# Stick-breaking attention: later key blocks added up by VectorE before the suffix matmuls

**Trace summary.** How to read it: one execution, slowest core, us unless ns; L and a number is a source line. 1 busy time by engine, 2 the same in 40 slices (tenths; PEclk the granted TensorE clock), 3 DMA queues, 4 the chain that set the end, 5 groups by cost and what they waited for, 6 DMA issues and landing times.

```text
span 1875.4 us, 29435 instructions
## 1 busy us (share of the span) xinstructions
PE 1841.6 (98%) x11817; PEld 1647.8 (88%) x11817; DVE 1426.8 (76%) x1309; ACT 912.5 (49%) x1110; POOL 503.8 (27%) x379
## 2 busy tenths in 40 slices
PE   6999999999999999999999999999999999999998
PEld 6999988887789999888999998888888889999886
DVE  7898876589888879755889885654777688899753
ACT  6444543355275445444554453434655475455442
POOL 3344402200023443001344410221333223443021
PEclk8999999999999999999999999999999999999999
DMA  8788642232277786436778742222111277886321
GB/s 226 181 196 192 159 138 90 74 95 68 79 154 183 182 200 157 135 90 146 181 175 194 187 139 91 89 90 68 46 45 45 68 159 173 202 192 173 114 90 45
DMA packets 228251, 248.84 MB, mean 133 GB/s; under 512 B 7781, under 2 KB 196273, under 8 KB 227649
## 3 DMA queue, kind: packets, MB, share of 16 engines
q1 hardware_dynamic: 179232, 195.58, 34.0%
q0 software_dynamic: 48816, 51.98, 18.0%
q10 hardware_dynamic: 112, 0.03, 0.0%
HBM read 241.27 MB, written 2.10 MB: 130 GB/s over the span
## 4 chain that ended last, share of the span: by engine, by line
PE 78%; DVE 10%; ACT 4%; issue 3%; POOL 2%; DMA 2%; DVEq 0%; ACTq 0%; POOLq 0%
PE ps L604 34%; PE ps L400 13%; PE ps L401 13%; PE ps L402 13%; DVE w_lo L1541 3%; DVE y L1834 2%; DMA stage<-in_w_ffn_gate_dram 2%; PE ps L934 2%; POOL chain L2164 1%; PE ps L913 1%; PE ps L919 1%; ACT w_hi L1074 1%; DVE w_lo L1512 1%; PE ps L566 1%; ACT w_hi L1036 1%
## 5 line engine op out<-in xcount | busy, mean ns | idle before, releaser
L1541 DVE TENSOR_TENSOR w_lo<-stage,w_hi 128x1024 fp32r<-128x1024 f32 x264 | 435.5, 1662 | 19.4 <-ACT w_hi L1074 17.9
L604 PE MATMUL ps<-xs_hi,w_hi 128*128 128x256 f32 x2464 | 340.7, 280 | 10.7 <-ACT w_hi L1074 9.1
L604 PE MATMUL ps<-xs_lo,w_hi 128*128 128x256 f32 x2464 | 338.6, 279 | 2.6 <-DVE xs_lo L1752 1.9
L604 PE MATMUL ps<-xs_hi,w_lo 128*128 128x256 f32 x2464 | 338.7, 279 | 0.5 <-DVE w_lo L1541 0.2
L604 PEld LDWEIGHTS ps<-xs_hi,w_hi 128*128 128x128 f32 x2464 | 309.2, 189 | 13.5 <-issue 12.9
L604 PEld LDWEIGHTS ps<-xs_lo,w_hi 128*128 128x128 f32 x2464 | 308.8, 189 | 3.6 <-DVE xs_lo L1752 2.5
L604 PEld LDWEIGHTS ps<-xs_hi,w_lo 128*128 128x128 f32 x2464 | 308.6, 189 | 1.6 <-DVE w_lo L1541 1.5
L400 PE MATMUL ps<-xs_hi,w_hi 128*128 128x512 f32 x704 | 278.7, 396 | 0.7 <-issue 0.4
L401 PE MATMUL ps<-xs_lo,w_hi 128*128 128x512 f32 x704 | 278.2, 395 | 0.0
L402 PE MATMUL ps<-xs_hi,w_lo 128*128 128x512 f32 x704 | 278.2, 395 | 0.0
L1074 ACT ACTIVATE w_hi<-stage 128x1024 fp32r<-128x1024 f32 x176 | 181.3, 1055 | 161.5 <-DMA stage<-in_w_ffn_gate_dram 113.3
(11 more groups left out here) (240 smaller groups left out, 2705.0 us busy)
## 6 DMA issues: line engine op xcount, KB each, us to landing
stage<-in_w_ffn_up_dram SPq DMA_DIRECT2D x88, 512.0 KB, 4.1
stage<-in_w_ffn_gate_dram SPq DMA_DIRECT2D x88, 512.0 KB, 5.9
stage<-in_w_ffn_down_dram SPq DMA_DIRECT2D x88, 512.0 KB, 3.8
chain<-in_w_ffn_gate_dram POOLq DMA_DIRECT2D x47, 512.0 KB, 7.6
stage<-in_w_ffn_gate_dram POOLq DMA_DIRECT2D x44, 512.0 KB, 8.5
chain<-in_w_ffn_up_dram SPq DMA_DIRECT2D x43, 512.0 KB, 7.2
stage<-in_w_qkv_dram SPq DMA_DIRECT2D x24, 512.0 KB, 4.7
stage<-in_w_in_ab_dram SPq DMA_DIRECT2D x16, 512.0 KB, 4.6
```

Source lines behind the costliest of these rows:

```text
L604: mm = pe.matmul(ps[:, bank + BANK_OF[item], t * HS:(t + 1) * HS], w[:, slot, (2 * k + t) * P:(2 * k + t + 1) * P], xs[:, PART_OF[item], k ...
L1541: dve.tensor_tensor(w_lo[:, slot, :], src, w_hi[:, slot, :].bitcast(F32), ALU.subtract).then_inc(item_lo_made, 1)
```

**Timings so far.**

| | before |
|---|---|
| median of 3 runs | 1883.11 us (1882.21 to 1883.39) |
| the profiled execution | 1877.12 us, span 1875.4 us |
| TensorE matmul busy | 1841.6 us (98%) |
| VectorE busy | 1426.8 us (76%) |
| ScalarE busy | 912.5 us (49%) |
| GpSimd busy | 503.8 us (27%) |
| granted TensorE clock, mean | 0.995 |

**Computes.**

```python
def step(carry, xs):                      # blocks of keys, last block first
    log_rem, acc = carry
    z = einsum("bhtd,bhsd->bhts", qf, kblk) * scale
    mask = (kj * Q_BLOCK + pos[None, :]) < (qi * Q_BLOCK + pos[:, None])
    log_keep = where(mask, -softplus(z), 0.0)
    suffix = cumsum(log_keep, axis=3, reverse=True) - log_keep
    log_a = log_sigmoid(z) + suffix + log_rem[..., None]
    a = where(mask, exp(log_a), 0.0)
    acc = acc + einsum("bhts,bhsd->bhtd", a, vblk)
    return (log_rem + sum(log_keep, axis=-1), acc)
```

**Patch.** Two elementwise additions on VectorE make, in place in `keep`, the sum of each block with all blocks after it (block 2 takes block 3, then block 1 takes block 2), after `keep_hi` and `keep_lo` were made from the unsummed values. The 768 columns of blocks 1 to 3 are then split into `later_hi` and `later_lo`, which have buffers of their own. For each half three matmuls with -1 follow, one from each summed block, in place of six; they stand behind the triangular matmuls of both halves. ScalarE's Abs of the next head waits for `later_lo` where it waited for `keep_lo`. To make room, `o_att` has two slots in place of eight, with a wait before one is written again.

```diff
--- before.py
+++ after.py
@@ -186,7 +186,9 @@
             keep = sb("keep", [P, SCORES], scope=att_scope)
             keep_hi = sb("keep_hi", [P, SCORES], F32R, att_scope)
             keep_lo = sb("keep_lo", [P, SCORES], F32R, att_scope)
-            o_att = sb("o_att", [P, DT, S], scope=att_scope)
+            later_hi = sb("later_hi", [P, SCORES - KEY_OFF[1]], F32R, att_scope)
+            later_lo = sb("later_lo", [P, SCORES - KEY_OFF[1]], F32R, att_scope)
+            o_att = sb("o_att", [P, 2, S], scope=att_scope)
             v_hi = sb("v_hi", [P, TT, D], F32R, att_scope)
             v_lo = sb("v_lo", [P, TT, D], F32R, att_scope)
         mixer_scope.close()
@@ -301,6 +303,9 @@
         keep_masked = sem("keep_masked")
         keep_hi_made = sem("keep_hi_made")
         keep_lo_made = sem("keep_lo_made")
+        later_added = sem("later_added")
+        later_hi_made = sem("later_hi_made")
+        later_lo_made = sem("later_lo_made")
         suffix_summed = sem("suffix_summed")
         prob_made = sem("prob_made")
         prob_masked = sem("prob_masked")
@@ -912,13 +917,13 @@
                     for b, cols in ((0, KEY_COLS[0]), (1, KEY_COLS[1] + KEY_COLS[3]), (2, KEY_COLS[2])):
                         pe.matmul(zcols(h, b, cols=cols), neg_tri[:, :], part[:, KEY_OFF[b]:KEY_OFF[b] + cols],
                                   start=False, stop=False, skip_group_check=True)
-
-                    for b in range(TT):
-                        for later in range(b + 1, TT):
-                            off = KEY_OFF[later]
-                            mm = pe.matmul(zcols(h, b, later - b), neg_ones[:, :],
-                                           part[:, off:off + KEY_COLS[later]],
-                                           start=False, stop=False, skip_group_check=True)
+                for part, made in ((later_hi, later_hi_made), (later_lo, later_lo_made)):
+
+                    pe.wait_ge(made, h + 1)
+                    for b in range(TT - 1):
+                        at = KEY_OFF[b + 1] - KEY_OFF[1]
+                        mm = pe.matmul(zcols(h, b, 1), neg_ones[:, :], part[:, at:at + KEY_COLS[b + 1]],
+                                       start=False, stop=False, skip_group_check=True)
                 mm.then_inc(suffix_summed, 1)
 
             def attend(h):
@@ -1442,7 +1447,7 @@
             def split_out(j):
 
                 act.wait_ge(o_copied, 2 * j + 2)
-                act.activation(v_hi[:, :, j * P:(j + 1) * P], o_att[:, j, :].rearrange("p (t c) -> p t c", t=TT),
+                act.activation(v_hi[:, :, j * P:(j + 1) * P], o_att[:, j % 2, :].rearrange("p (t c) -> p t c", t=TT),
                                ACT.Copy).then_inc(o_hi_made, 1)
 
             split_proj(0)
@@ -1460,7 +1465,7 @@
                 if h < HEADS:
                     act.wait_ge(scores_summed, h + 1)
                     if h >= 1:
-                        act.wait_ge(keep_lo_made, h)
+                        act.wait_ge(later_lo_made, h)
                     step(act.activation(keep[:, :], zall(h), ACT.Abs))
                     step(act.activation(keep[:, :], keep[:, :], ACT.Exp, scale=-1.0))
                     act.activation(keep[:, :], keep[:, :], ACT.Ln, bias=1.0).then_inc(log1p_made, 1)
@@ -1474,7 +1479,9 @@
                 if h >= 2:
                     act.wait_ge(att_summed, h - 1)
                     r = slice(DH * (h % 2), DH * (h % 2) + DH)
-                    act.activation(o_att[r, (h - 2) // 2, :], ps[r, 7, :], ACT.Copy).then_inc(o_copied, 1)
+                    if h >= 6:
+                        act.wait_ge(o_lo_made, (h - 2) // 2 - 1)
+                    act.activation(o_att[r, (h - 2) // 2 % 2, :], ps[r, 7, :], ACT.Copy).then_inc(o_copied, 1)
                 if h >= 3 and h % 2:
                     split_out((h - 3) // 2)
                 if h % 2 and h <= 13:
@@ -2016,10 +2023,22 @@
                 at = 3 * (h % 2) * 512
                 return ps[:, :, :].rearrange("p a c -> p (a c)")[:, at:at + SCORES]
 
+            def add_later(h):
+
+                for n, b in enumerate((2, 1)):
+                    more, of = KEY_OFF[b + 1], slice(KEY_OFF[b] + P, KEY_OFF[b] + KEY_COLS[b])
+                    dve.tensor_tensor(keep[:, of], keep[:, of], keep[:, more:more + KEY_COLS[b + 1]],
+                                      ALU.add).then_inc(later_added, 1)
+                    dve.wait_ge(later_added, 2 * h + n + 1)
+                dve.tensor_copy(later_hi[:, :], keep[:, KEY_OFF[1]:SCORES]).then_inc(later_hi_made, 1)
+                dve.wait_ge(later_hi_made, h + 1)
+                dve.tensor_tensor(later_lo[:, :], keep[:, KEY_OFF[1]:SCORES], later_hi[:, :].bitcast(F32),
+                                  ALU.subtract).then_inc(later_lo_made, 1)
+
             def split_out(j):
                 dve.wait_ge(o_hi_made, j + 1)
                 cols = slice(j * P, (j + 1) * P)
-                dve.tensor_tensor(v_lo[:, :, cols], o_att[:, j, :].rearrange("p (t c) -> p t c", t=TT),
+                dve.tensor_tensor(v_lo[:, :, cols], o_att[:, j % 2, :].rearrange("p (t c) -> p t c", t=TT),
                                   v_hi[:, :, cols].bitcast(F32), ALU.subtract).then_inc(o_lo_made, 1)
 
             def add_part(q):
@@ -2061,6 +2080,8 @@
                     dve.wait_ge(keep_hi_made, h + 1)
                     dve.tensor_tensor(keep_lo[:, :], keep[:, :], keep_hi[:, :].bitcast(F32),
                                       ALU.subtract).then_inc(keep_lo_made, 1)
+                    dve.wait_ge(keep_lo_made, h + 1)
+                    add_later(h)
                 if 13 <= h < HEADS:
                     add_part(2 * (h - 13) + 1)
                 if 1 <= h <= HEADS:
```

**Forecast.** TensorE bounds the steady heads before; with the passes VectorE's loop makes TensorE wait. Delays of 5.5 us in first heads, 2.5 in steady, some 6 in last, less 1 for loose coupling, were summed as +14 us: 1896 us, range 1887 to 1903.

**Effect.** The kernel now needs 0.81% more time.

| | before | after |
|---|---|---|
| median | 1881.91 us (1877.34 to 1883.39, 6 runs) | 1897.49 us (1888.18 to 1902.62, 6 runs) |
| ratio, with 95% interval | 1 | 1.0081 (1.0052 to 1.011) |
| profiled execution | 1877.12 us, span 1875.4 us | 1888.18 us, span 1886.3 us |

The account below looks back on a forecast made before the run.

Parts of the forecast that it names:

- TensorE set the period before: Steady heads: TensorE gives 12.42 us between keep passes, VectorE waiting 3.54 and 0.76 us for ScalarE in alternate heads.
- The price of the passes: VectorE, each head: adds 0.29 and 0.43 us, narrow cast 0.56, subtraction 0.96; with gaps 2.3 us.
- they stand in a loop: VectorE's loop: ScalarE's next Abs waits for the new passes, so two heads take 25.3 us against 24.84 before.
- The sum by parts: Whole kernel: delays in first, steady and last heads, less 1 us, together +14 us, giving 1896 us.
- 5.5 us in the first heads: First heads, where ScalarE already waited for keep_lo twice: VectorE's stream delayed by 5.5 us.
- 2.5 in the steady ones: Steady heads: VectorE's stream delayed by 2.5 us, as TensorE starts to wait.
- loose coupling: Whole sum: 1 us taken off the added time because the engines are loosely coupled.
- the reason given for the last heads: Last heads: additions to the residual stand behind the new VectorE passes, some 6 us more.
- this coupling: Head 13: TensorE and VectorE already wait for each other over the output projection (3.16 us), so VectorE's delay reaches TensorE whole.
- The strongest way to the other side: VectorE's run-ahead of 3 us absorbs the passes, TensorE keeps its saving: 1875 us; chance of faster by over 0.2%: 0.08.

**Why the prediction was right, and which step missed.**

**The direction and the size were right: 1896 us said, range 1887 to 1903, 1897.49 us measured, ratio 1.0081 (1.0052 to 1.011).** The main cause is VectorE's four new passes per head, on the last of which ScalarE's next Abs waits. With them alone, the six matmuls per half left as they were, the kernel took 1.0085 of the time before (1.0065 to 1.0105), as much as with the whole change; with the three matmuls alone it took 0.9967 (0.9953 to 0.9982). The exchange gives TensorE 6 to 7 us and costs VectorE's loop 16.

**TensorE set the period before, with room on VectorE for less than the passes need.** The prediction read this from a keep pass every 12.42 us with waits of 3.54 and 0.76 us for ScalarE. It held. Two steady heads took 24.84 us before, 23.5 with the three matmuls alone, and 25.23 with the change; forecast were 23.6 and 25.3. The critical chain in these heads went from TensorE alone to VectorE, ScalarE and GpSimd alone.

**The price of the passes, 2.3 us a head, was right.** They took 0.30, 0.44, 0.57 and 0.97 us in the chain, with gaps of 0.02 us. The forecast came from two row lengths, 0.69 us at 512 columns and 1.49 at 1280, for the passes with two tensors, and from 0.84 us at 1280 for the cast. The Trainium skill, "VectorE: DVE Perf Modes", in the section on the TRN2 errata, has (N+151)/0.96 ns for an fp32 addition of two tensors of N columns. An estimate from it for the subtraction at 768 columns is 957 ns. The trace agrees, with 0.96 us in VectorE's timeline.

**That they stand in a loop, not in a queue with slack, was right.** `keep` has one buffer, and ScalarE's next Abs waits for the last new pass. With a second buffer for `keep` and the same passes, two heads took 24.1 us, the first three heads 32.2 in place of 36.4, and the kernel 1.0033 (1.0014 to 1.0052) of before. So 8.6 of the 14.5 us that the heads lost come back with that buffer, and the nine steady heads then even took 2.1 us less than before. In the first heads part of what it gave may be a wait that the kernel before had too, since its Abs waited for `keep_lo` there.

**The sum by parts came out near.** Forecast were 5.5 us in the first heads, 2.5 in the steady ones and 6 in the last, 14 together, less 1 for loose coupling; the traces have 5.3 up to head 3, 2.6 from there to head 12 and 6.6 from head 12 to the end of the heads, together 14.5. The 5.5 us were given for two heads in which ScalarE waited for `keep_lo` already, and two times 2.3 us are only 4.6. In the traces the first head grew by 2.35 us, the whole price, the second by 1.9 and the third by 1.1, so that the term came out near in part by luck.

**The step that missed is the reason given for the last heads.** The prediction laid their 6 us mostly to the additions to the residual, which stand behind the new passes in VectorE's queue. With one of the two additions in each head moved ahead, the heads from 12 to the end took 62.6 us against 61.7, no gain: TensorE's waits moved on to the tiles of the other ones, 2.0 and 2.9 us. The larger share lay in one place. At head 13 TensorE's first output tile waits for the scaling of the last projection, which stood behind the four passes and the prob split: a wait of 4.8 us where before it was 0.4. After it the granted clock was 0.50 (1.2 GHz), and twelve matmuls ran in about 4.9 us in place of 2.9. With that one scaling moved ahead of the passes and the prob split, and all additions left behind the passes, the wait was 0.16 us and these heads took 56.8 us, 4.9 less, against 55.1 before. That leaves 1.7 us for the additions and all else, or 3.7 us against the 53.1 that these heads took with the three matmuls alone. The prediction named this coupling but put no price of its own on it, and had no slow clock in its sum. It took a wait of 3.16 us at head 13 for one of both engines, where it is VectorE's wait for TensorE and TensorE's own was 0.43 us. That its size for these heads came out near is luck, a too high price for the additions in place of both. How much of the 4.9 us is the wait and how much the clock follows only from the trace (about 2 us by the clock), since no run took one without the other. In the time of the whole kernel this gain was not seen clearly (1.0072, 1.0041 to 1.0103).

**The strongest way to the other side did not come.** It was that the 3 us by which VectorE ran ahead of TensorE would absorb the passes. Run-ahead is spent once, and here it was never there to spend. In the kernel before, the suffix matmuls of the first head began 1.5 us before the end of `keep_lo`, those of the third 1.25 us after it, and only from the fourth head on 2.4 to 2.9 us after it. With the change VectorE's loop was slower than TensorE in every pair of heads, by 25.2 against 23.5 us, and up to head 11 that lead never grew past 1.4 us.

**What to carry to other kernels.**

Before work is moved from the bound engine to one that looks three quarters busy, follow the receiving engine's loop through one period: its own passes, the passes of others that its buffer waits for, and what they wait for. If that loop plus the new passes is longer than the period, the saving is gone and the difference is added. A second buffer for the tile that closes the loop can be worth more than the work taken away (here about 9 us of the kernel against 6 to 7), and passes on which another engine waits should stand ahead of new work in the queue, above all where two stages overlap.

**What the runs showed of the hardware.**

- The granted clock fell after short waits of TensorE. After the wait of 4.8 us it was at 1.2 GHz, and 512 columns came every 0.43 us. But it was also there after a wait of only 1.3 us two output tiles later in the change (0.57 in the window from 1468 to 1472 us), where with VectorE's passes alone a wait of 1.3 us at the same tile was followed by 1.00. After 2.0 us it was 0.59 with the residual additions first, and 1.00 later in the change's own heads. The wait's length alone did not tell. The Trainium skill, "TensorE: Matmul & The Clock Gate", section "What's actually happening", has the same two levels, 1.2 and 2.4 GHz, set by how busy TensorE has been recently. The traces agree on the two levels, with 0.43 and 0.23 us for 512 columns.
- Each dependent VectorE pass started 0.02 to 0.03 us after the end of the one before it, so four small passes in a chain cost hardly more than their durations.
- Code that no kernel here alters took between 1292.2 and 1303.9 us up to the first keep pass, in seven executions. So a gain of 4 us in one stage can show in the trace of that stage and not in the time of such a kernel, as with the scaling moved ahead.
